# A two-layer hybrid decoder step: mixer slots reordered, a zero-fill moved, small matmuls padded to 72

## The edit

Slots of the mixer are renumbered; the second QK product gets the bank of chunk 0 (`CB[0][1]`) in place of the shared one; the v transposes go to the other bank of the chunk; the zero-fill of the DRAM buffer moves from ScalarE's DMA queue, after the first gate/up, to GpSimd's queue, after the first norm; one weight split of the first FFN moves ahead of the gating arithmetic; and operands with 64 or fewer rows or columns are widened to 72 (the last block of tokens is the last 72 in place of the last 8, small sample tiles get zeroed extra rows or columns, identity matmuls become transposes). The paired scores keep 64 rows. Cut to its core:

```diff
+                if cold and isinstance(f, int) and f == 5:
+                    split()
+                    split = lambda: None
                 finish(f, j, split)
...
+        FULL = 72
+        LAST = slice(N - FULL, N)
+        SB = slice(FULL - B, FULL)
...
         def turn(out, src):
             n = src.shape[0]
-            if n == P and src.shape[1] == P:
-                return TE.transpose(out, src, ident)
-            return TE.matmul(out, src, con[0:n, K_ID:K_ID + n], start=True, stop=True)
+            return TE.transpose(out, src, con[0:n, K_ID:K_ID + n])
...
-                if i in (34, 35):
-                    pe_pred(L, 1, 8 * (i - 34) + k)
+                if i == 33 and k >= KT // 2:
+                    pe_pred(L, 1, 2 * k - KT)
+                    pe_pred(L, 1, 2 * k - KT + 1)
+                if i == 34:
+                    pe_pred(L, 1, KT + k)
...
-            for b, (c0, c1, _, p1) in enumerate(BLK):
-                mm = turn(BA_[0:p1, 272 + 8 * b:280 + 8 * b], ba8[0:8, c0:c1])
+            for b, part in enumerate((tok(0), tok(1), LAST)):
+                mm = turn(BA_[0:part.stop - part.start, FULL * b:FULL * b + FULL], ba8[0:FULL, part])
...
-                TE.matmul(B7[0:32, o + 8:o + 9], osq[:, :], one_col, start=True,
+                TE.matmul(B7[0:FULL, o + 8:o + 9], osq[:, :], one_col, start=True,
...
-        def act_zero_dram(L):
-            SE.wait_ge(ready0, 9)
-            half = P // 2
+        def pool_zero_dram():
             for c in range(2):
-                for h in range(H):
-                    SE.dma_start(bass.AP(t_dram[c].tensor, h * HSTEP, [[P, P], [half, 2], [1, half]]),
-                                 prod[:, :].unsqueeze(1).to_broadcast([P, 2, half])).then_inc(d_zero, 16)
+                GE.dma_start(matrices(t_dram, c), pair[:, 0:P].unsqueeze(1).to_broadcast([P, H, P])).then_inc(d_zero, 16)
...
-        QKB = BA_
+        QKB = (BA_, CB[0][1])
         def pe_qk_product(L, c):
             if c:
-                TE.wait_ge(a_dn.sem, a_dn.at(L, "PT", 0))
+                TE.wait_ge(a_dn.sem, a_dn.at(L, "B", 0))
...
         def pe_v_turn(L, c):
-            TE.wait_ge(v_dn.sem, v_dn.at(L, "T", c, 6))
-            pe_turn(L, c, lambda h: cvt("v", h)[:, tok(c)], CB[c][1], "v tok", (v_conv, ("silu", 2)))
+            TE.wait_ge(v_dn.sem, v_dn.at(L, "Y", c, 6))
+            pe_turn(L, c, lambda h: cvt("v", h)[:, tok(c)], CB[c][0], "v tok", (v_conv, ("silu", 2)))
...
-            turn(banks[2][0:48, 256 * r:256 * r + P], dstk[:, 48 * r:48 * r + 48].bitcast(F32))
+            turn(banks[2][0:FULL, 256 * r:256 * r + P], dstk[:, 24 * r:24 * r + FULL].bitcast(F32))
```

More of the change, by code:

```diff
@@ L76 @@
 K_ROWSEL = K_MROW + 32
-NCON = K_ROWSEL + 16
+NCON = K_ROWSEL + 32
 class Signal:
@@ L144, in host_constants @@
         c[r, K_ROWSEL + 8 * (r // 24) + r % 8] = 1
+        c[24 + r, K_ROWSEL + 16 + 8 * (r // 24) + r % 8] = 1
     return c
@@ L638, in build @@
         mx, nm, den, esk, rec = [place(n, 16) for n in ("mx", "nm", "den", "esk", "rec")]
-        sT, sl, pts = place("sT", 64), place("sl", 130), place("pts", 64)
+        sT, sl, pts = place("sT", 72), place("sl", 130), place("pts", 64)
         rmat, pvs, oas = [place(n, 32) for n in ("rmat", "pvs", "oas")]
-        prod, qsq = place("prod", 64), place("qsq", 64)
+        pair = place("pair", 136)
+        prod, qsq = pair[:, 0:64], pair[:, 64:128]
         smax, snm, sden, sesk, srec = [place(n, 1) for n in ("smax", "snm", "sden", "sesk", "srec")]
         oss, ovar, orst = place("oss", 8), place("ovar", 8), place("orst", 8)
-        qkp, qkb, dlt, tmp32, osq, osv, osr = [place(n, 32) for n in ("qkp", "qkb", "dlt", "tmp32", "osq", "osv", "osr")]
+        qkp, qkb, dlt, tmp32, osv, osr = [place(n, 32) for n in ("qkp", "qkb", "dlt", "tmp32", "osv", "osr")]
+        osq = place("osq", 72)
         rows0 = place("rows0", 256, F32R, at=sq_at)
@@ L768, in dve_ba_scale @@
             VE.wait_ge(w_used.sem, w_used.at(L, U_BA + 1))
-            VE.tensor_tensor(ba8[0:8, :], banks[7][0:8, 0:N], rs[0:8, :], ALU.mult).then_inc(v_ba.sem, v_ba.mark("ba8"))
+            VE.tensor_tensor(ba8[0:FULL, :], banks[7][0:FULL, 0:N], rs[0:FULL, :], ALU.mult).then_inc(v_ba.sem, v_ba.mark("ba8"))
         def pe_ba_turn(L):
             TE.wait_ge(v_ba.sem, v_ba.at(L, "ba8"))
-            for b, (c0, c1, _, p1) in enumerate(BLK):
-                mm = turn(BA_[0:p1, 272 + 8 * b:280 + 8 * b], ba8[0:8, c0:c1])
+            for b, part in enumerate((tok(0), tok(1), LAST)):
+                mm = turn(BA_[0:part.stop - part.start, FULL * b:FULL * b + FULL], ba8[0:FULL, part])
             mm.then_inc(pe_ba.sem, pe_ba.mark("turned"))
@@ L779, in dve_ba @@
             VE.wait_ge(pe_ba.sem, pe_ba.at(L, "turned"))
-            VE.tensor_copy(bt[:, 0:16], BA_[:, 272:288]).then_inc(v_ba.sem, v_ba.mark("bt"))
-            VE.tensor_copy(bt[0:B, 16:24], BA_[0:B, 288:296]).then_inc(v_ba.sem, v_ba.mark("bt2"))
+            VE.tensor_copy(bt[:, 0:16].rearrange("p (b c) -> p b c", b=2),
+                           BA_[:, 0:2 * FULL].rearrange("p (b c) -> p b c", b=2)[:, :, 0:8]).then_inc(v_ba.sem, v_ba.mark("bt"))
+            VE.tensor_copy(bt[0:FULL, 16:24], BA_[0:FULL, 2 * FULL:2 * FULL + 8]).then_inc(v_ba.sem, v_ba.mark("bt2"))
             VE.wait_ge(v_ba.sem, v_ba.at(L, "bt2"))
@@ L807, in dve_ba_sample @@
             VE.wait_ge(a_ba.sem, a_ba.at(L, "sample decay"))
[L808 to L811, removed]
+            d4 = dx[0:FULL, :].rearrange("p (v h b) -> p v h b", v=2, h=4)
+            own = con[0:FULL, K_ID + FULL - B:K_ID + FULL]
+            VE.tensor_tensor(d4[:, 0], bc(egx[0:FULL, 0:4], B), bcm(own, 4), ALU.mult).then_inc(v_ba.sem, v_ba.mark("dx0"))
+            VE.tensor_tensor(d4[:, 1], bc(bet[0:FULL, 8:12], B), bcm(own, 4),
                              ALU.mult).then_inc(v_ba.sem, v_ba.mark("dx"))
@@ L827, in act_ba_sample @@
             SE.wait_ge(v_ba.sem, v_ba.at(L, "g"))
-            SE.activation(egx[0:B, 0:4], g_[0:B, 8:12], ACT.Exp).then_inc(a_ba.sem, a_ba.mark("sample decay"))
+            SE.activation(egx[0:FULL, 0:4], g_[0:FULL, 8:12], ACT.Exp).then_inc(a_ba.sem, a_ba.mark("sample decay"))
         def pe_decays(L):
@@ L834, in pe_decays @@
                 TE.matmul(BA_[:, 304 + 8 * n:312 + 8 * n], con[:, k:k + P], g_[:, 0:8], start=True, stop=True)
-            TE.matmul(BA_[:, 336:400], con[0:B, K_ONES:K_ONES + P], dx[0:B, :], start=True,
+            TE.matmul(BA_[:, 336:400], con[0:FULL, K_ONES:K_ONES + P], dx[0:FULL, :], start=True,
                       stop=True).then_inc(pe_ba.sem, pe_ba.mark("decays"))
@@ L973, in pe_sample_spread @@
             TE.wait_ge(v_dn.sem, v_dn.at(L, "sample diag", "q"))
-            TE.matmul(BA_[:, 416:480], con[0:32, K_ONES:K_ONES + P], dgs[0:32, :], start=True,
+            TE.matmul(BA_[:, 424:488], con[0:FULL, K_ONES:K_ONES + P], dgs[0:FULL, :], start=True,
                       stop=True).then_inc(pe_dn.sem, pe_dn.mark("sample spread"))
@@ L1112, in pool_T_out @@
             if L == 0 and c == 0:
-                GE.wait_ge(d_zero, 128)
+                GE.wait_ge(d_zero, 32)
             GE.wait_ge(g_mix.sem, g_mix.at(L, "solved", c))
@@ L1146, in pe_Z @@
             TE.wait_ge(a_dn.sem, a_dn.at(L, "U", c, lv - 1))
+            if c == 0 and lv == LEV_FIRST:
+                TE.wait_ge(a_dn.sem, a_dn.at(L, "PT", 1))
             for h in range(H):
                 if lv == 6:
-                    mm = TE.matmul(CB[c][1][0:64, 64 * h:64 * h + 64], M[c]["Y"][:, 64 * h:64 * h + 64],
+                    mm = TE.matmul(CB[c][1][0:FULL, 64 * h:64 * h + 64], M[c]["Y"][:, 64 * h:64 * h + FULL],
                                    hs(M[c]["U"], h)[:, 64:128], start=True, stop=True)
@@ L1183, in pe_qk_product @@
             for h in range(H):
-                mm = TE.matmul(hs(QKB, h), cvt("q", h)[:, tok(c)], kraw(c, h), start=True, stop=True)
+                mm = TE.matmul(hs(QKB[c], h), cvt("q", h)[:, tok(c)], kraw(c, h), start=True, stop=True)
             mm.then_inc(pe_dn.sem, pe_dn.mark("qk", c))
@@ L1363, in pe_k_rope @@
             TE.wait_ge(a_at.sem, a_at.at(L, "k sq"))
-            for b, (c0, c1, _, p1) in enumerate(BLK):
-                mm = TE.matmul(B7[0:p1, 300 + 2 * b:302 + 2 * b], k_scr[:, c0:c1], con[:, K_BLK2:K_BLK2 + 2],
-                               start=True, stop=True)
+            for b, part in enumerate((tok(0), tok(1), LAST)):
+                mm = TE.matmul(B7[0:part.stop - part.start, 300 + 2 * b:302 + 2 * b], k_scr[:, part],
+                               con[:, K_BLK2:K_BLK2 + 2], start=True, stop=True)
             mm.then_inc(pe_at.sem, pe_at.mark("k rope"))
@@ L1390, in pe_k_turn_att @@
             TE.wait_ge(v_ba.sem, v_ba.at(L, "kb"))
-            for b, (c0, c1, _, p1) in enumerate(BLK):
-                mm = turn(BA_[0:p1, b * P:(b + 1) * P], kT[:, c0:c1])
+            for b, part in enumerate((tok(0), tok(1), LAST)):
```

(104 more changed lines are left out.)

47 lines of the change are left out of this document (23 added, 24 removed).

## The computation

```python
h = x + 0.5 * swiglu_ffn(rms_norm(x, ffn1_norm), ffn1_w_gate_up, ffn1_w_down)
u = rms_norm(h, mix_norm)
aq, ak, av, dn_raw, dn_z, dn_b, dn_a, gate_a, gate_d = split_in(u @ w_in)
# attention: q, k normed and rotated, window 128, sinks; sample tokens against a cache
s = einsum('bnqhgd,bnkhd->bnhgqk', q, k) / sqrt(HEAD_DIM)
o_a = softmax(concat([where(mask, s, -inf), sink]))[..., :-1] @ v
# gated delta rule: short convolution + silu, then in chunks (samples: one step each)
A = where(j < i, beta * (k @ k.T) * decay, 0)
sol = triangular_solve(eye + A, concat([v * beta, k * (beta * exp(G))]))
u = u_b - w @ S;  o_d = q_dec @ S + ((q @ k.T) * decay) @ u;  S = S * g_last + k_dec.T @ u
o_d = rms_norm(o_d, dn_out_norm) * silu(z)
h = h + (sigmoid(gate_a) * (o_a @ w_attn_o) + sigmoid(gate_d) * (o_d @ w_dn_o)) @ w_out
y = h + 0.5 * swiglu_ffn(rms_norm(h, ffn2_norm), ffn2_w_gate_up, ffn2_w_down)
```

## Where the time went without the edit

| | before |
|---|---|
| time, median of 3 | 1280.95 us (1280.65 to 1281.18) |
| the profiled execution's own time | 1285.2 us |
| its span | 1283.4 us |
| TensorE matmul busy | 1257.4 us (98%) |
| VectorE busy | 897.7 us (70%) |
| ScalarE busy | 591.1 us (46%) |
| GpSimd busy | 104.5 us (8%) |
| mean granted TensorE clock | 0.996 |
| chain that ended last, TensorE's share | 88% |

### Profiler output for the unedited kernel

One profiled execution on the slowest core, in us unless ns is written; L12 is line 12 of the kernel. 1 busy time (PEld: TensorE's weight loads), 2 busy tenths in 40 slices (PEclk: granted clock), 3 DMA queues, 4 the chain that ended last, 5 costly groups with the idle time before them and its releaser, 6 DMA issues.

```text
span 1283.4 us, 25789 instructions
## 1 busy us (share of the span) xinstructions
PE 1257.4 (98%) x10262; PEld 1234.7 (96%) x10262; DVE 897.7 (70%) x1565; ACT 591.1 (46%) x823; POOL 104.5 (8%) x193
## 2 busy tenths in 40 slices
PE   6999999999999999999999999999999999999999
PEld 6999999989998999999999999999999989999999
DVE  6777556877658977775567776577775688777755
ACT  5444343544346444443444443455434455444443
POOL 1000001065000000000000001002720000000000
PEclk9999999999999999999999999999998999999999
DMA  7455756533333545545545556554333336555554
GB/s 271 156 178 190 241 202 232 195 123 123 132 107 129 201 170 195 193 167 208 198 153 195 192 168 241 199 182 147 116 111 129 110 136 214 179 194 168 192 197 165
DMA packets 40707, 224.56 MB, mean 175 GB/s; under 512 B 6848, under 2 KB 12288, under 8 KB 15392
## 3 DMA queue, kind: packets, MB, share of 16 engines
q1 hardware_dynamic: 29088, 205.19, 45.8%
q10 hardware_dynamic: 11072, 15.91, 3.7%
q0 software_dynamic: 480, 2.54, 0.6%
HBM read 215.70 MB, written 10.19 MB: 176 GB/s over the span
## 4 chain that ended last, share of the span: by engine, by line
PE 88%; DVE 6%; ACT 2%; issue 1%; DMA 1%; ACTq 1%; POOL 0%; DVEq 0%; SPq 0%; POOLq 0%
PE bank L332 27%; PE bank L333 25%; PE bank L334 25%; DVE wlo L313 2%; PE bank L1023 1%; PE bank L1134 1%; DVE cv L860 1%; PE bank L1709 1%; ACT whi L308 1%; PE bank L1152 1%; PE bank L935 1%; ACTq L1079 1%; DMA x<-xT 0%; PE bank L678 0%; PE bank L1619 0%
## 5 line engine op out<-in xcount | busy, mean ns | idle before, releaser
L332 PE MATMUL bank<-xh,whi 128*128 128x264 f32 x2032 | 594.8, 293 | 10.6 <-DVE xl L2563 8.7
L333 PE MATMUL bank<-xl,whi 128*128 128x264 f32 x2032 | 577.8, 284 | 0.0
L334 PE MATMUL bank<-xh,wlo 128*128 128x264 f32 x2032 | 577.3, 284 | 0.0
L313 DVE TENSOR_TENSOR wlo<-raw,whi 128x2048 fp32r<-128x2048 f32 (+2 forms) x248 | 437.9, 1771 | 39.2 <-ACT whi L308 38.0
L332 PEld LDWEIGHTS bank<-xh,whi 128*128 128x128 f32 x2032 | 384.9, 189 | 16.2 <-DVE wlo L2556 8.7
L333 PEld LDWEIGHTS bank<-xl,whi 128*128 128x128 f32 x2032 | 385.2, 190 | 0.1
L334 PEld LDWEIGHTS bank<-xh,wlo 128*128 128x128 f32 x2032 | 383.0, 188 | 0.0
L308 ACT CAST whi<-raw 128x2048 fp32r<-128x2048 f32 (+1 forms) x191 | 355.0, 1860 | 35.7 <-PE bank L334 24.2
L332 PE MATMUL bank<-hh,whi 128*128 128x264 f32 x704 | 201.1, 286 | 1.9 <-DVE wlo L313 1.9
L334 PE MATMUL bank<-hh,wlo 128*128 128x264 f32 x704 | 200.6, 285 | 0.0
L333 PE MATMUL bank<-hl,whi 128*128 128x264 f32 x704 | 199.5, 283 | 0.0
(11 more groups left out here) (396 smaller groups left out, 1384.6 us busy)
## 6 DMA issues: line engine op xcount, KB each, us to landing
raw<-stream SPq DMA_DIRECT2D x193, 1024.0 KB, 4.8
states<-states ACTq DMA_DIRECT2D x4, 1024.0 KB, 4.9
out_dns<-states ACTq DMA_DIRECT2D x8, 512.0 KB, 4.0
raw<-stream SPq DMA_DIRECT2D x2, 512.0 KB, 6.6
kc<-kct ACTq DMA_DIRECT2D x2, 512.0 KB, 5.3
vc<-vct ACTq DMA_DIRECT2D x2, 512.0 KB, 6.1
out_ks<-kcache POOLq DMA_DIRECT2D x2, 508.0 KB, 4.0
out_vs<-vcache POOLq DMA_DIRECT2D x2, 508.0 KB, 6.3
```

Of the source, the lines that this page charges most:

```text
L313: return nc.vector.tensor_tensor(slot(wlo, r, lo, hi), slot(raw, r, lo, hi), slot(whi, r, lo, hi).bitcast(F32), ALU.subtract)
L332: nc.tensor.matmul(out, wh, mh, start=start, stop=False)
L333: nc.tensor.matmul(out, wh, ml, start=False, stop=False)
L334: return nc.tensor.matmul(out, wl, mh, start=False, stop=stop)
```

## Expected

TensorE, at 98% of the span, was taken to bound the kernel. Three quarters of 9.7 us of waits (7.3 us) plus 1.25 us of clock made 8.6 us off 1280.95, so about 1272 us, range 1266 to 1279.

## On the chip

Run time went down by 1.2%.

| | before | after |
|---|---|---|
| time, median | 1281.18 us (5 runs, 1280.65 to 1283.94) | 1266.87 us (5 runs, 1263.67 to 1268.88) |
| ratio after to before | | 0.9881, 95% interval 0.9862 to 0.9901 |
| profiled execution, span | 1283.4 us | 1261.8 us (its time 1263.67 us) |
| TensorE matmul busy | 1257.4 us | 1240.3 us |
| TensorE idle (span less busy) | 26.0 us | 21.5 us |

The account below looks back on a forecast made before the run.

Parts of the forecast that it names:

- 7.3 us of shorter waits: Mixer and first FFN: three quarters of 9.7 us of waits ending on TensorE counted as gain.
- 1.25 us of clock: First FFN, layer 0: clock reads 0.75 for 5 us behind the longest wlo wait; 0.25 x 5 us counted as gain.
- the padding to 72: Small matmul operands: no gain counted and nothing taken off, as only a few dozen matrix instructions a layer grow.
- The waits in the mixer: Decay products (1.6 us), QK products (2.1 and 1.2 us) and odl (1.3 us): reorderings go at these TensorE waits.
- The weight split pulled ahead in the first FFN: Before the gating work: should remove most of the 3.5 us on wlo outside its longest wait of 1.9 us.
- The zero-fill: Layer 0, first FFN: eight 256-byte-piece fills issued at full DMA rings, 1.9 us wait; become two 512-byte-piece fills at the start.
- the low stretch in the mixer: Clock 0.51 at 965 to 970 us, worth 2.45 us; timed runs need not have had it, no gain counted.
- The way to the slower side: Zero-fill collides with the weight stream's cold start (3 us), three clock losses of 2.45 us, half the gain: about 1286 us; slower 0.08.
- The half of it that said the clock would be lost more often: Denser mixer loses the clock once or twice in each layer; three such losses of 2.45 us counted.

## Afterwards

### Why the prediction was right in direction and too small

It gave 1272 us: 8.6 us less than before, from 7.3 us of shorter waits and 1.25 us of clock, and nothing either way for the wider operands. The measured median is 1266.87 us, 14.3 us below before, at the lower edge of the range of 1266 to 1279.

The step that failed is the one that counted nothing for the padding to 72, and that padding is the main cause of the measured gain: 7.8 us by its width alone, at full clock, beside 7.1 us for the order and 2.5 us for the zero-fill. With the operands 64 wide in place of 72 and nothing else changed (identity matmuls in both), the kernel took 1271.66 us against 1267.10 us, and at full clock 1270.8 us against 1263.0 us, 7.8 us more; transposes in place of the identity matmuls give 1.0 us of the 8.8 us to the changed kernel. In the slots of before the same holds: the old kernel with the zero-fill moved took 1278.2 us at full clock, the new one with the old slot numbers 1269.1 us, which is 9.1 us less (this step has the transposes, the banks of the second QK product and the moved split in it as well).

The prediction started from the premise that only what fills TensorE's idle time or keeps its clock up can shorten the run, and took the padding for a measure against the clock. The cost of the narrow operands is neither: it lies in what the profile calls busy. Matched one to one between the 64-wide and the 72-wide kernel, 90 neighbouring matmuls took 17.9 us from start to start at 64 and 9.5 us at 72, 93 ns less each.

That the time still came out at the range's edge is in part luck, as the other terms were off both ways. Zero-fill and order brought 9.6 us at full clock where 7.3 us of waits were counted, and the clock took back 4.3 us where 1.25 us were to be won.

At full clock the four corners fit one another:

| time at full clock, us | narrow operands | 72 wide |
|---|---|---|
| slots of before | 1278.2 (one run, zero-fill moved) | 1269.1 |
| slots after | 1270.8 | 1262.0 (1263.67 less 1.7 of low clock) |

The step from left to right is worth 9.1 and 8.8 us, the order 7.4 and 7.1 us, and the zero-fill 2.5 us ahead of them (1280.6 to 1278.2): 18.6 us in all. The first row has one run on the left and two on the right, and the step down on the left has the banks and the moved split in it.

- The waits in the mixer: three quarters of the listed waits were counted. The order did bring about that: the new kernel with the old slot numbers is 7.1 us slower at full clock and 5.3 us by the medians. But it came as a balance. TensorE's waits for the chunk matrices m0P and m1B and for the delta branch's odl (2.1 and 1.2, 1.6 and 1.3 us) are gone, and waits of 0.4 to 0.6 us on other results came in. In the mixers 9.8 us of waits became 6.7 us; with the old slots at the new width they are 12.0 us (the 1.2 us stay gone there), most likely because a faster TensorE comes earlier to the same wait.
- The weight split pulled ahead in the first FFN was to remove most of 1.6 us. It removed none of it: 1.59 us idle at 50 to 60 us became 1.52 us at 60 to 65 us.
- The zero-fill: the 1.9 us wait and the low clock behind it were put down to its small pieces where the DMA rings are full. Moving the zero-fill removed both, 2.2 us by the medians, but the reason was another. The weights had landed at 139.6 us; ScalarE, which has to round them, was issuing the eight transfers for 6.8 us and began its rounding at 153.2 us in place of 146.4 us. With the zero-fill on GpSimd there is no wait though the DMA engines are as full.
- The clock: the prediction said that the timed runs need not have had the low stretch in the mixer, and that the padding brings no gain there. It brings none: the five runs after have a mean clock of 0.994 to 0.999, none of them 1.000, while five of 13 runs of before have 1.000. That is where 18.6 us became 14.3 us: the median run after lies 4.9 us above the 1262.0 us of full clock, that of before 0.6 us above 1280.6 us. The same doubt should have gone to the 1.25 us that it did count: runs of the kernel before at a clock of 1.000 took 1280.39 to 1281.13 us, so the 1280.95 us that it started from hold, by their time, no low clock that could be won back.
- The way to the slower side, a collision of the zero-fill with the cold start, didn't come: in the first 40 us TensorE was busy for 30.0 us, before 30.4 us. The half of it that said the clock would be lost more often did. (Its terms, 10.35 us of losses against half the gain of 8.6 us, add up to 1287 us and not 1286.)

That the width makes the small products slow is shown by the two kernels that differ in the width alone. What in TensorE causes it isn't shown. Why the 72-wide kernel in the new order loses the clock more often than the 64-wide one (four runs at 0.999 to 1.000, against 0.994 to 0.999 in nine runs of the two 72-wide ones) stays open; nothing was tried on it.

### What to carry to other kernels

Where an engine is busy all the time, read the starts of its instructions, not only its waits: a small matmul that costs more from start to start than a full one of the same moving width is a cost that no list of waits shows. If small operands of up to 64 rows or columns stand alone between full ones, widen them past 64 with zeroed rows or tokens that are there anyhow (72 was tried here, no width between); that was worth 7.8 us of 1271, about as much as all the reordering. Before a late result is put down to a full DMA, look at what the engine that makes it was doing: here it was issuing transfers. And when one part of a change makes an engine faster, expect its waits to grow until the order is fitted to it.

### What was not expected of the hardware

Where a full operand and one of 64 rows or columns stand next to each other, the weight loader was idle for 0.17 us before three of the four loads of the place looked at, on the way in as on the way out; with 72 there was no such gap.

Issuing a transfer isn't free for the engine that does it: eight transfers of 64 KB took ScalarE's sequencer 0.61 to 1.68 us each, 6.8 us in which it did no rounding.

In all profiled executions in which the clock fell inside a mixer, it fell to half, the lower of its two levels (1.2 GHz), within 0.9 us of the end of one group: the 16 matmuls of the sample tokens' probabilities with the cached values, 128 rows by 8 moving columns, right behind eight with 64 columns. In the profile after, by the timeline of TensorE's matmuls:

```profile
320.75 1.00 PE L1141 MATMUL bank<-m1T,m1B 128*128 128x64 f32 x8
321.59 1.90 PE L1576 MATMUL bank<-pts,vc 128*128 128x8 f32 x16
323.35 0.37 PE L333 MATMUL bank<-xh,whi 128*128 128x264 f32 x1
...
323.73 0.42 PE L335 MATMUL bank<-xh,wlo 128*128 128x264 f32 x1
323.95 0.42 PE L333 MATMUL bank<-xh,whi 128*128 128x264 f32 x1
```

The weight products behind it go from 0.28 to 0.42 us, with 0.22 us from start to start in place of 0.12 us. TensorE hadn't been idle: it was busy for all of the 4 us. In the other layer of the same execution the same group ran and the clock stayed up: of its twelve runs in the six profiled executions, the clock fell at eight. That the group is the cause isn't shown, as nothing was run without it. The five timed runs of this program took 1263.67 to 1268.88 us at mean clocks of 0.999 to 0.994; where the clock fell in those that weren't profiled isn't known.
